# Half of the first half's inverse loads moved to ScalarE's DMA queue, the turn of the substituted blocks moved to VectorE, two level copies moved ahead of two low parts

## The edit

Three things change. In the first half the three loads of the inverses as they are (`t64`) are issued by ScalarE, after it has done `forget_keys`; the four loads of the turned ones (`tt`) stay with SyncE. In both halves VectorE makes the turned copy itself, as the last step of `substitute`, and ScalarE makes none. In the first half VectorE does the low parts of two weights (`lows(e, "AB", 1, 0)`, those of K 2 and K 3 of the second half) after `level_x32` and `level_y32`, and no longer ahead of them.

```diff
+        def load_untransposed(e, th):
+            for b, dst in enumerate((t64[0:B, :, 0:B], t64[B:2 * B, :, B:2 * B], t64[2 * B:3 * B, :, 0:B])):
+                e.dma_start(dst, t_dram[th][:, b].rearrange("m r c -> r m c")).then_inc(sem("inv_loaded"), 16)
+
         def load_inverses(e, th):
             e.wait_ge(sem("inv_stored"), 32 * (th + 1))
             e.wait_ge(sem("zeroed"), 2)
             if th:
                 e.wait_ge(sem("vn_done"), HT)
-            for b, dst in enumerate((t64[0:B, :, 0:B], t64[B:2 * B, :, B:2 * B], t64[2 * B:3 * B, :, 0:B])):
-                e.dma_start(dst, t_dram[th][:, b].rearrange("m r c -> r m c")).then_inc(sem("inv_loaded"), 16)
+            if th:
+                load_untransposed(e, th)
             for b in range(NB):
                 rows = slice(b * B, (b + 1) * B)
                 e.dma_start(tt[rows, :, rows], tt_dram[th][:, b].rearrange("m r c -> r m c")).then_inc(sem("inv_loaded"), 16)
@@ ScalarE @@
-        def turned_inverses(e, th):
-            e.wait_ge(sem("sub"), th + 1)
-            n = NM * NB
-            signal(e.activation(s_m[th][0:n, :].rearrange("p (c r) -> p r c", r=B), s_t[th][0:n, :].rearrange("p (r c) -> p r c", c=B), ACT.Copy), "sub_t")
@@
             unit_act(e, ("HI", 0, 0))
-            turned_inverses(e, 0)
             unit_act(e, ("HI", 0, 1))
 
             take_dense(e, ("AB", 1, 0))
             forget_keys(e, 0)
+            e.wait_ge(sem("inv_stored"), 32)
+            e.wait_ge(sem("zeroed"), 2)
+            load_untransposed(e, 0)
             unit_splits(e, ("AB", 1, 0))
@@
             weights(e, 1)
-            turned_inverses(e, 1)
             unit_act(e, ("F", 1, 1))
@@ VectorE, in substitute @@
                 if i == B - 2:
                     signal(ins, "sub")
+                    e.wait_ge(sem("sub"), th + 1)
+                    signal(e.tensor_copy(s_m[th][0:n, :].rearrange("p (c r) -> p r c", r=B), s_t[th][0:n, :].rearrange("p (r c) -> p r c", c=B)), "sub_t")
@@ VectorE @@
             substitute(e, 0, 20, B - 1)
             lows(e, "HI", 0, 0)
             forgets(e, 0)
+            level_x32(e, 0)
+            level_y32(e, 0)
             lows(e, "AB", 1, 0)
-            level_x32(e, 0)
-
-            level_y32(e, 0)
             level_x64(e, 0)
```

More of the change, by code:

```diff
@@ L1303, in _ @@
             forgets(e, 0)
-            lows(e, "AB", 1, 0)
             level_x32(e, 0)
             level_y32(e, 0)
+            lows(e, "AB", 1, 0)
             level_x64(e, 0)
```

## What the kernel has to compute

```python
def gated_delta_rule(q, k, v, g, beta):      # 4 heads x 128, S = 1024
    ...
    m = jnp.where(strict, einsum("bnhid,bnhjd->bnhij", k_beta, k) * decay, 0.0)
    sol = lax.linalg.triangular_solve(m, rhs, left_side=True, lower=True, unit_diagonal=True)
    u, w = sol[..., :dv], sol[..., dv:]
    ...
    # scan over the chunks: v_new = u - w @ state; o = ...; state = ...
def hybrid_layer(x, ...):
    proj = rms_norm(x, norm1) @ w_in          # split into the inputs of the mixers
    mix = concat([stick_breaking_attention(...), gated_delta_rule(...) * silu(z), hgrn2_recurrence(...)])
    x = x + mix @ w_out
    ff = silu(rms_norm(x, norm2) @ w_gate) * (rms_norm(x, norm2) @ w_up)
    return x + ff @ w_down
```

## Where the time went without the edit

| what | value |
|---|---|
| time, median of 3 runs | 494.13 us (493.17 to 495.18) |
| the profiled execution: its own time, span of its slowest core | 491.53 us, 489.8 us |
| spans of the eight cores | 478.7 to 489.8 us |
| PE busy, DVE busy, ACT busy (share of the span) | 89%, 70%, 55% |
| the chain that ended last | PE 52%, DVE 23%, ACT 9%, DMA 9%, issue 5% |

### One profiled run, no edit

One profiled execution on the slowest core, in us unless ns is written; L12 is line 12 of the kernel. 1 busy time (PEld: TensorE's weight loads), 2 busy tenths in 40 slices (PEclk: granted clock), 3 DMA queues, 4 the chain that ended last, 5 costly groups with the idle time before them and its releaser, 6 DMA issues.

```text
span 489.8 us, 7773 instructions; the slowest of 8 cores (478.7 to 489.8 us)
## 1 busy us (share of the span) xinstructions
PE 434.4 (89%) x3017; PEld 370.2 (76%) x3017; DVE 343.2 (70%) x585; ACT 267.2 (55%) x461; POOL 76.3 (16%) x90
## 2 busy tenths in 40 slices
PE   1798979999974998989999878899999899999994
PEld 1597868798943777877897658799874799998993
DVE  1788676588972556587589969535575799878984
ACT  3698765632742145485642375265434677577563
POOL 7262222050000012111140221105010100000000
PEclk9999998999988799999999989999999999999999
DMA  6821521335137011422434232059979999999701
GB/s 210 304 91 52 161 90 44 91 83 130 44 65 188 1 44 45 146 69 87 108 107 130 83 68 61 1 176 287 307 279 294 343 345 337 337 342 337 270 1 43
DMA packets 26804, 75.94 MB, mean 155 GB/s; under 512 B 13760, under 2 KB 13840, under 8 KB 22032
## 3 DMA queue, kind: packets, MB, share of 16 engines
q1 hardware_dynamic: 26768, 75.45, 49.2%
HBM read 73.33 MB, written 2.11 MB: 154 GB/s over the span
## 4 chain that ended last, share of the span: by engine, by line
PE 52%; DVE 23%; ACT 9%; DMA 9%; issue 5%; SPq 1%; POOL 0%; DVEq 0%; ACTq 0%
PE banks L1882 6%; PE banks L1884 5%; PE banks L1883 5%; PE banks L1516 4%; DVE pages L1109 4%; PE banks L1518 4%; PE banks L1517 4%; DVE area L1108 4%; DVE ring_l L469 3%; DMA ring_plain<-in_w_down 3%; DMA pages<-in_x 2%; DMA ring_plain<-in_w_channels 2%; PE banks L1868 2%; DVE area L1063 2%; PE banks L1667 2%
## 5 line engine op out<-in xcount | busy, mean ns | idle before, releaser
L1516 PE MATMUL banks<-act_h,ring_h 128*128 128x512 f32 (+1 forms) x200 | 82.9, 414 | 3.2 <-ACT area L646 2.4
L1517 PE MATMUL banks<-act_l,ring_h 128*128 128x512 f32 (+1 forms) x200 | 78.1, 391 | 0.0
L1518 PE MATMUL banks<-act_h,ring_l 128*128 128x512 f32 (+1 forms) x200 | 78.1, 391 | 0.0
L1063 DVE SCALAR_TENSOR_TENSOR area<-area 128x512 f32<-128x512 f32 (+1 forms) x60 | 40.7, 678 | 23.1 <-ACT area L607 21.6
L1516 PEld LDWEIGHTS banks<-act_h,ring_h 128*128 128x128 f32 x200 | 39.0, 195 | 12.5 <-issue 3.2
L1518 PEld LDWEIGHTS banks<-act_h,ring_l 128*128 128x128 f32 x200 | 38.6, 193 | 8.1
L469 DVE TENSOR_TENSOR ring_l<-ring_plain,ring_h 128x1024 fp32r<-128x1024 f32 x28 | 34.4, 1230 | 13.8 <-ACT ring_h L595 13.6
L1517 PEld LDWEIGHTS banks<-act_l,ring_h 128*128 128x128 f32 x200 | 39.0, 195 | 6.2
L1569 PE MATMUL banks<-ring_h,act_h 128*128 128x256 f32 x128 | 38.4, 300 | 3.4 <-ACT area L654 3.4
L595 ACT ACTIVATE ring_h<-ring_plain 128x1024 fp32r<-128x1024 f32 x32 | 33.8, 1058 | 12.8 <-DMA ring_plain<-in_w_channels 12.6
L1571 PE MATMUL banks<-ring_h,act_l 128*128 128x256 f32 x128 | 36.7, 287 | 0.0
(11 more groups left out here) (338 smaller groups left out, 1128.4 us busy)
## 6 DMA issues: line engine op xcount, KB each, us to landing
ring_plain<-in_w_channels SPq DMA_DIRECT2D x28, 512.0 KB, 4.2
ring_plain<-in_w_tokens SPq DMA_DIRECT2D x18, 512.0 KB, 5.3
ring_plain<-in_w_down SPq DMA_DIRECT2D x6, 1024.0 KB, 11.6
pages<-in_w_up SPq DMA_DIRECT2D x5, 1024.0 KB, 17.1
act_plain<-in_w_gate SPq DMA_DIRECT2D x5, 1024.0 KB, 14.9
pages<-in_x SPq DMA_DIRECT2D x8, 512.0 KB, 8.9
act_plain<-in_w_out SPq DMA_DIRECT2D x2, 2048.0 KB, 17.6
pages<-in_w_gate SPq DMA_DIRECT2D x3, 1024.0 KB, 14.8
```

The costliest lines, as they stand in the source:

```text
L1063: ins = e.scalar_tensor_tensor(out=dst, in0=raw[:, n % 2, tap:tap + width], scalar=cw[:, tap, ch:ch + 1], in1=dst, op0=ALU.mult, op1=ALU.add)
L1516: e.matmul(to[:, cols], wh[:, k, :], act_h[:, half, k, cols], start=(k == 0), stop=False, skip_group_check=True)
L1517: e.matmul(to[:, cols], wh[:, k, :], act_l[:, half, k, cols], start=False, stop=False, skip_group_check=True)
L1518: mm = e.matmul(to[:, cols], wl[:, k, :], act_h[:, half, k, cols], start=False, stop=(k == KT - 1), skip_group_check=True)
```

## Timing with the edit

The kernel now needs 1.2% more time.

The changed kernel takes 500.11 us (median of 7 runs, 497.06 to 500.5); the kernel before, run beside it, 494.85 us. The ratio is 1.0121, 95% interval 1.0084 to 1.0157: it became slower by 1.2%, 5 to 6 us. The profiled execution took 498.86 us.

The account below looks back on a forecast made before the run. It took TensorE to be held at the doubling of the inverses by waits for loads and VectorE's copy; 4.8 - 1 + 2, about 6 us gained, gave 488.2 us, range 483.5 to 493.5.

Parts of the forecast that it names:

- The copy of level_32's result stands behind a low part: First half, level_32: with VectorE's copy ahead of a late weight's low part, TensorE's whole 4.79 us wait should go.
- The three loads on ScalarE's queue arrive 0 to 3 us later: First half, inverse loads: ScalarE's three share the DMA engines with K weights issued sooner, arriving 0 to 3 us later, likeliest 1.
- In the second half the 3.4 us wait goes: Second half: TensorE's 3.4 us wait for ScalarE's copy of F goes, VectorE's work comes up to 1.96 us later; net gain likeliest 2.
- The late stages move along: Late stages, whose weights stream in behind the mixers: they were expected to move along with the gain of about 6 us.
- The strongest other way: Loads land 6 us late behind 1 MB of K weights, VectorE's 1.96 us goes uncompensated: 497.3 us; chance of slower 0.08.

## Afterwards

### Why the prediction was wrong

It said 488.2 us, some 6 us faster; the changed kernel takes 500.11 us, 1.2% slower than before (ratio 1.0121, 1.0084 to 1.0157).

The main cause of the outcome is TensorE's clock in the second half. Before, TensorE stood 3.37 us there until ScalarE had copied the result of a product (F) out of its bank, which ScalarE did only after its turned copy of the inverses. With VectorE making the turned copy, that wait went. TensorE did twelve matmuls of the next product and then stood in two other waits, 2.89 us for the attention weights and 1.54 us for the low part of a weight, both of which hang on VectorE's work. Behind them it ran at half clock (granted 0.50, which is 1.2 GHz) to 300 us, where before it was back at 1.00 by 292; behind a third wait of 1.62 us, which was there before as well, it ran at half clock once more, from about 317 to 327. Three measurements show the cause. This one part of the change, made alone in the kernel before, took 499.86 us (ratio 1.0142, 1.0066 to 1.0217). Filling the first two waits with 38 transposes that nobody reads, with all of the change in place, brought the clock to 1.00 there and the time to 494.18 us (ratio to before 0.9996, 0.9951 to 1.0040). Filling the third as well gave 490.38 us (0.9919, 0.9892 to 0.9946). The Trainium skill says in "TensorE: Matmul & The Clock Gate", section "Part 1: The HAM clock gate (the "warmup" mystery)", that "the default state is throttled, and activity releases the throttle". The traces agree in part: with the transposes in the waits the granted clock stayed at 1.00, but in the changed kernel it stayed at 0.50 from 292 to 300 us although TensorE was busy for 4.00 of every 4.00 us.

The steps of the prediction are judged one by one. Stages are means over the eight cores; `level_32` and `level_64` are the two steps in which TensorE doubles the size of the inverses.

- *The copy of level_32's result stands behind a low part, and with the copy first the wait of 4.79 us goes.* The mechanism was right and the size was not. The wait is gone in all eight cores of the changed kernel, but 4.79 us was the wait of the slowest core; before, the cores waited 0.11 to 4.79 us, 2.35 us in the mean. From level_32 to level_64 the first half took 12.42 us before and 9.30 after, 3.1 us less. With that order and all loads on SyncE, level_64 began 21.24 us after the first half's substitution, against 25.49 before; of these 4.25 us, 1.03 lie ahead of level_32 (12.04 against 13.07) and 3.2 behind it.
- *The three loads on ScalarE's queue arrive 0 to 3 us later, likeliest 1.* This term was sized too small. Counted from the end of the substitution, level_32 began at 16.86 us with them and at 13.07 before: 3.8 us later, more than the 3.1 us that the new order won. With only these loads back on SyncE it began at 12.00, and with the rest kept the kernel took 493.86 us (ratio 0.9998, 0.9966 to 1.0030), not 500. The loads took 8.6 us from issue to landing, against 2.9 us on SyncE's queue before. The prediction saw that two weights would be issued sooner and share the DMA engines with the loads, but charged only 1 us for it; their issues had ended by 144.36 us, those of the three loads by 144.92. Beside the weights the loads' queue sent 92 packets a microsecond, and before, without weights beside them, SyncE's queue sent 649 of such packets. The Trainium skill states in "DMA: Bandwidth & Descriptors", section "Issuing engines are not separate DMA queues", that transfers issued by the scalar, sync or gpsimd engine run on the same 16 DMA engines and interleave, whichever of them started them; the trace fits this, with 8.6 against 2.9 us for the same 64 KB.
- *In the second half the 3.4 us wait goes, VectorE is later by at most 1.96 us, net gain likeliest 2.* The wait went, and VectorE's copy took 1.07 us. The sign of the sum was wrong: the stages up to level_64's second part lost 7.0 us (35.82 to 42.83). The step that failed is that a wait taken away was counted as time won, without asking where TensorE would stand next and at which clock it would go on. As waits alone, too, little was won: from the wait for F on, up to level_64, TensorE waited 3.37, 1.47 and 1.62 us in the slowest core before, 6.46 in all, and in that place 2.89, 1.54 and 1.62 us after, 6.05 in all. With the clock held at 1.00 by the transposes, level_64 did begin 1.91 us sooner than before, but that this is near the forecast of 2 is luck, as a part of it is the clock's: the kernel before ran at half clock here for some 3 us, and its twelve matmuls behind the wait for F took 2.9 us, where the same twelve took 1.8 at full clock in the changed kernel.
- *The late stages move along.* They did, within 1 us: from level_64's second part to the end the cores took 167.9 us before and 168.9 after, in the mean.
- *The strongest other way, 497.3 us, by loads that land late behind the weights and VectorE's later work.* Its first half came true in kind: the loads were late behind the weights and ate the gain of the order. Its second half named VectorE's 1.96 us; the loss there was the clock's.

Why TensorE came back to full clock after some 3 us behind one wait of 3.37 us, and only after 10 us or more behind waits of 2.89 and 1.54 us, stays open. For the second slow stretch the traces say more. With the second half's turn on ScalarE again, as before, four of eight cores still had it (10.4 to 10.8 us between the parts of level_64, 6.1 in the others), while before the change none had, although the second half's order is the same in these two kernels. What differs in the traces is timing. In the three kernels with that turn on ScalarE (the one before, the changed one with only that turn put back, and the one with the three loads put back as well), 24 cores in all, the clock had risen behind the wait for F 23.49 to 24.07 us before the third wait ended in the 16 cores that stayed at full clock, and 22.89 to 23.43 us before it in the 8 that fell. So shifts of under a microsecond between the rise of the clock and the third wait go with the outcome, and in these kernels the order of the second half does not fix it; what sets the moment of the rise was not shown.

### What to carry to other kernels

When a change takes away a wait of TensorE, follow TensorE to where it stands next, and read the granted clock by stretches of a few microseconds on both sides. Here two short waits in place of one went with a loss of 7 us that no list of waits shows, and work that nobody reads, put into those waits and a third, won it back. Before a wait is entered into a sum, look at it in every core: 4.79 us in the slowest core was 2.35 us in the mean. A second issuing queue brought nothing here: small loads that the critical path waits for were served better ahead of the large ones on the same queue than beside them on another (2.9 against 8.6 us to land). And split a change that has several parts before judging it: one part here won 3 to 4 us, one ate them, and one lost 7.

### What the runs showed of the hardware

- The clock can stay at half with a busy engine: in the changed kernel TensorE was busy 4.00 of 4.00 us in both stretches from 292 to 300 us, at a granted clock of 0.50.
- The same wait of 1.62 us ahead of level_64 was followed by full clock in all cores before, by half clock in all cores of the changed kernel, and by either in different cores of one execution when the second half's turn was back on ScalarE; there the clock had risen 23.49 to 23.95 us before the end of the wait in the four cores that kept it, and 22.89 to 23.43 us before in the four that lost it.
- 38 transposes of 128x128, 4.5 us of work placed in waits, took the changed kernel from 1.0121 of the time before to 0.9996.
- Packets of small loads on ScalarE's queue went out at 92 a microsecond while SyncE's queue carried weights, and at 570 in the microsecond in which few of the weights were left.
